# Causal attention loop on eight cores: fillers and the first head's scores move ahead of the values in TensorE's order

**Trace summary.** One profiled execution on the slowest core, in us unless ns is written; L12 is line 12 of the kernel. 1 busy time (PEld: TensorE's weight loads), 2 busy tenths in 40 slices (PEclk: granted clock), 3 DMA queues, 4 the chain that ended last, 5 costly groups with the idle time before them and its releaser, 6 DMA issues.

```text
span 1622.9 us, 55892 instructions; the slowest of 8 cores (1605.2 to 1622.9 us)
## 1 busy us (share of the span) xinstructions
PE 1483.8 (91%) x22978; PEld 749.6 (46%) x22978; DVE 885.0 (55%) x1184; ACT 1386.9 (85%) x1946; POOL 312.8 (19%) x288
## 2 busy tenths in 40 slices
PE   4889999999996899999999999999999999998993
PEld 2344444444333554444554444455555455454541
DVE  6978888887866552212553122464221356666657
ACT  4598887888675899898999999999999988998992
POOL 2224444444564100000110000011000011000000
PEclk9999999999997999999999999999999999999997
DMA  8944334433217212221111221111222020334344
GB/s 207 238 144 136 117 97 153 136 111 111 69 38 177 72 35 61 77 66 64 42 42 53 85 77 61 51 42 42 77 87 77 28 87 23 126 132 157 132 158 157
DMA packets 42952, 155.94 MB, mean 96 GB/s; under 512 B 5456, under 2 KB 7120, under 8 KB 40272
## 3 DMA queue, kind: packets, MB, share of 16 engines
q1 hardware_dynamic: 41696, 144.90, 27.9%
q0 software_dynamic: 1008, 7.47, 2.7%
HBM read 106.86 MB, written 52.95 MB: 98 GB/s over the span
## 4 chain that ended last, share of the span: by engine, by line
PE 74%; DVE 8%; ACT 8%; issue 7%; DMA 2%; DVEq 0%; SPq 0%; POOL 0%; POOLq 0%; ACTq 0%
PE psx L1104 26%; PE psx L950 13%; PE psx L1130 12%; ACT pt L1278 6%; PE psx L1146 6%; PE psx L1083 5%; PE psx L963 2%; PE psx L1011 2%; PE psx L1021 2%; PE psx L1000 1%; DVE rc L1539 1%; DMA xt<-xt 1%; PE psx L980 1%; PE psx L1067 1%; PE psx L1061 1%
## 5 line engine op out<-in xcount | busy, mean ns | idle before, releaser
L1278 ACT ACTIVATE pt<-psx 128x512 bf16<-128x512 f32 (+2 forms) x1306 | 1002.8, 902 | 76.0 <-PE psx L1104 72.3
L1104 PE MATMUL psx<-qr,kt 128*32 128x512 bf16 (+3 forms) x9216 | 752.0, 367 | 26.4 <-issue 11.5
L1104 PEld LDWEIGHTS psx<-qr,kt 128*32 128x32 bf16 x9216 | 304.7, 96 | 346.3 <-issue 240.7
L1130 PE MATMUL psx<-pt,vp 128*32 128x512 bf16 (+3 forms) x4608 | 344.4, 365 | 5.6 <-issue 3.9
L1485 DVE TENSOR_TENSOR rr<-psx,xo 128x512 f32<-128x512 f32 x128 | 87.9, 690 | 387.1 <-PE psx L1083 386.3
L1146 PE MATMUL psx<-pt,vp 128*32 128x512 bf16 (+3 forms) x2304 | 227.9, 365 | 2.7 <-issue 2.7
L1644 POOL TENSOR_TENSOR ps<-px,eb 128x512 bf16<-128x512 f32 x128 | 169.6, 1344 | 180.0 <-ACT px L1247 155.5
L1667 POOL COPY swp<-rc 64x512 f32<-64x512 f32 x31 | 19.5, 630 | 935.8 <-DVE rc L1524 935.8
L1130 PEld LDWEIGHTS psx<-pt,vp 128*32 128x32 bf16 x4608 | 139.7, 97 | 66.3 <-issue 10.8
L1083 PE MATMUL psx<-wo,g 128*32 128x512 bf16 x1792 | 158.8, 387 | 10.6 <-DVE rr L1485 4.7
L950 PE MATMUL psx<-ho,w3g 128*128 128x512 bf16 x512 | 122.0, 384 | 3.7 <-DVE qst L1411 3.6
(11 more groups left out here) (139 smaller groups left out, 1603.6 us busy)
## 6 DMA issues: line engine op xcount, KB each, us to landing
xt<-xt SPq DMA_DIRECT2D x15, 2048.0 KB, 9.9
xo<-x_own SPq DMA_DIRECT2D x32, 512.0 KB, 5.4
r_spill<-rr SPq DMA_DIRECT2D x32, 512.0 KB, 3.3
xo<-r_spill SPq DMA_DIRECT2D x32, 512.0 KB, 4.2
out<-ob SPq DMA_DIRECT2D x32, 512.0 KB, 3.0
q_spill<-qst SPq DMA_DIRECT2D x32, 256.0 KB, 3.0
g_spill<-sg SPq DMA_DIRECT2D x16, 512.0 KB, 3.0
qr<-q_spill SPq DMA_DIRECT2D x32, 256.0 KB, 3.5
```

Source lines behind the costliest of these rows:

```text
L1104: m = e.matmul(PSX[rows, o:o + 512 - c0], lhsT=KT[hh][:, k0:k0 + 32], rhs=QR[m_ % 4][:, hh, c0:512], start=True, stop=not (diag and t == 0))
L1130: m = e.matmul(bank(VB)[32 * c:32 * c + 32, c0:512], lhsT=VP[:, kbs[t], 2 * hh, 32 * half:32 * half + 32], rhs=PT[(2 * d + hh) % 5][:, t, ...
L1278: m = e.activation(out=PT[k % 5][:, part, 0:w], in_=src, func=AF.Exp)
```

**Starting point.**

| what | value |
|---|---|
| median of 3 runs (range) | 1636.07 us (1617.85 to 1682.09) |
| profiled execution, its own time | 1624.42 us |
| its span, slowest core; all cores | 1622.9 us; 1605.2 to 1622.9 us |
| PE busy | 1483.8 us (91%) |
| ACT busy | 1386.9 us (85%) |
| DVE busy | 885.0 us (55%) |
| chain that ended last, by engine | PE 74%, DVE 8%, ACT 8%, issue 7% |
| chain, by line | L1104 scores 26%, L950 13%, L1130 values 12%, L1278 exponentials 6%, L1146 sums 6%, L1083 output pieces 5% |
| exponentials L1278 | x1306, 1002.8 us busy, 76.0 us idle before them, 72.3 of it after L1104 |

**Computes.**

```python
kv = (rmsnorm(kv_lat, kv_a_norm) @ w_kv_b).reshape(B, S, 8, 128)   # k_nope 64, v 64
for each block of 128 queries i:
    s = (q_nope @ k_nope.T + q_pe @ k_pe.T) * 96 ** -0.5
    s = where(key_idx <= q_idx, s, -inf)
    p = softmax(s)
    o = p @ v                                       # (B, S, 512)
y = concat([o, o_b], -1) * silu(gate)               # o_b: sliding-window group
x = x + y @ w_out
return rmsnorm(x, final_norm)
```

**Patch.** Within each pair of slots, after the second head's scores, the fillers and then the next pair's first-head scores are issued, and only then the values and sums. Nothing else differs.

```diff
             for d in range(NS // 2):
                 if 2 * d + 3 < NS:
                     scores(2 * d + 3)
-                products(d)
+                for en in fill[2 * d] + fill[2 * d + 1]:
+                    filler(en)
                 if 2 * d + 4 < NS:
                     scores(2 * d + 4)
+                products(d)
                 sums(d)
-                for en in fill[2 * d] + fill[2 * d + 1]:
-                    filler(en)
             for en in fill[NS]:
                 filler(en)
```

**Forecast.** The prediction took ScalarE to set the pace, TensorE following closely, with 45.6 us of 800 spent waiting for scores to be won. A gain of 10 to 15 us and a 12 us loss summed to about zero: 1629 us, range 1604 to 1656.

**Effect.** Change in run time: +0.79%.

The changed kernel takes 1633.36 us (median of 20 runs) against 1619.73 us (20 runs of the kernel before). The ratio is 1.0079, 95% interval 1.0058 to 1.0100: slower by about 13 us. The profiled execution took 1634.74 us, its span is 1633.2 us; the other cores took 1616.6 us and more.

The account below looks back on a forecast made before the run.

Parts of the forecast that it names:

- zero sum: Whole kernel: 10 to 15 us won and 12 us lost sum to about zero; within 2% had chance 0.81.
- the next pair's filler waits up to 1.5 us for the bank: Chunk boundaries: TensorE stands up to 1.5 us; at half of them, half hidden behind exponentials, 15 x 0.8 = 12 us lost.
- the scores come more evenly and win 10 to 15 us: Some 100 filler bursts and 31 boundaries: longest gap 0.2 us shorter with three fillers or more, 10 to 15 us won.
- the two halves of the move could be weighed apart: Pairs and boundaries: two opposing effects, evener scores (10 to 15 us won) and fillers waiting for the bank (12 us lost).
- at worst the bank wait falls at all 31 boundaries and costs 46 us: Nearly every boundary: ScalarE starved in full, 31 x 1.5 = 46 us, about 1674 us; slower by over 2% had chance 0.11.

**Why the prediction was wrong.**

In what follows a group is four matmuls, about 0.215 us of TensorE; a pair of slots is one step of the attention loop (one `d` of the diff); a filler is other work put between, with one bank that VectorE has to read; a pass is a quarter of the loop, one pair of heads in eight chunks.

I forecast no change, 1629 us, as the difference of a gain of 10 to 15 us and a loss of about 12 us. The kernel became slower by 0.79% (0.58 to 1.00%), about 13 us. The absolute median, 1633.36 us, lay inside the range, but the forecast of a zero sum failed: the loss came at about its forecast size, and no net gain stood against it.

**The main cause.** In the last quarter of the attention loop TensorE's fillers wait for VectorE, which reads their one bank in its own order, behind the accumulators, the reciprocals and the output blocks. The change asks for the bank about 1.1 us (five groups of matmuls at 0.215 us) earlier in each pair of slots and puts the next head's scores, the values and the sums behind that wait; and as the values come later, VectorE itself is later too. In the seventh chunk of that pass a filler waited 3.79 us instead of 2.48, and ScalarE stood 4.60 us instead of 2.56. Over the whole pass the waits of over 0.5 us ahead of fillers rose from 6.0 to 17.7 us, and ScalarE's idle times of over 1 us from 11.4 to 21.9 us. The pass took 290.8 us instead of 280.2; the other three together moved by 1 us. With the old order restored in the last pass alone it took 279.4 us again, and with the old order in 32 of the 544 pairs, the first four of each chunk of that pass, 285.2 us and a ratio of 1.0034. TensorE's waits of over 0.3 us in that pass, whatever they were for, go with it: 13.6 us before, 23.1 with the change, 18.5 with the 32 pairs restored, 13.9 with the whole pass restored. The place of the loss is shown by these runs; that it is the waits, and not the new order of scores and values in that pass as such, is read from the traces. The 5 us that remain with the 32 pairs restored were not isolated. The trace of that kernel has 2.5 us more of waits ahead of fillers than the kernel before, and 2.7 us in which the first values of a chunk wait for the accumulator copy, which neither of the two orders has in that pass.

**That VectorE reads the accumulators before the last pair's fillers, so that the next pair's filler waits up to 1.5 us for the bank**: right in mechanism. The trace shows 1.65 us of it on every core at four of the 31 boundaries, three of them in the last pass, and ScalarE idle for 2.23 us behind one of them. The Trainium skill, TensorE: Matmul & The Clock Gate, section "Architectural detail: the array is 16× 32×32, not 1× 128×128", says that ScalarE's and VectorE's queues are strictly first in, first out; the trace agrees, the filler was complete at 1329.3 us and was read at 1331.33, behind two copies. But the step had the place too narrow. I counted half of 31 boundaries at 0.8 us each; in fact the first three passes show no net loss, and in the last one the waits also come four to five pairs after a boundary, and are longer there. Letting VectorE read those fillers first didn't shorten the last pass (291.9 us), but that run doesn't acquit the wait: TensorE then stood up to 1.9 us in the middle of the same filler, for a reason that the profile doesn't name.

**That the scores come more evenly and win 10 to 15 us**: this is the term that failed; no net gain was measured. In the first three passes the waits ahead of fillers grew by 6.7 us and the time by 1 us, so some 6 us at most (an estimate from these two) were won and used up. I compared the longest stretch for pairs with three fillers or more, and took 1.02 us, the recorded duration of one exponential, for its period. The 544 pairs hold 612 filler groups, and 327 pairs hold exactly one. A pair has two stretches, from one place where TensorE waits for ScalarE to the next, and for one filler they went from 4 and 4 groups to 3 and 5; three fillers or more stand in 28 pairs. The period is shorter than I took it. The chain of the kernel before, core 4, where exponentials follow one another (start, us, line):

```profile
1253.79 0.71 ACT pt L1278
...
1254.69 0.72 ACT pt L1278
...
1255.60 0.73 ACT pt L1278
```

They start 0.90 us apart; over the loop the median distance between the ends of full ones is 0.917 us. Five groups are 1.08 us, four are 0.86 us: with one filler the old order fitted into an exponential and the new one does not. The Trainium skill, ScalarE: Activation LUTs, section "What ACT_TABLE_LOAD costs", says that successive activations overlap by about 93 ns; the trace agrees in kind, with 0.1 us and more between 0.917 and the recorded 1.02. ScalarE's idle time ahead of second-head slots did fall over the loop, 37 to 22 us, but ahead of first-head slots it rose from 31 to 44 us. In the last pass alone it was 17 to 9 us and 9 to 25 us.

**That the two halves of the move could be weighed apart**: they can't. The first head's scores ahead of the values, alone, cost 2.7% (3.2% by the slowest of cores 4 to 7), and the stretch behind them grows to five groups and all fillers; the fillers' move alone costs 1.2% (1.5%); together they balance and cost 0.8%, nearly all of it in the last pass. Neither half alone was foreseen; that the stretch is what ranks the orders is an argument that agrees with these two runs, not one that a run isolated.

**That at worst the bank wait falls at all 31 boundaries and costs 46 us**: it didn't come; four boundaries show the wait.

**What to carry to other kernels.**

Here work with a wait of its own did less harm behind the scores that ScalarE needed next than ahead of them: the last pass held 6.0 us of such waits in the one order and 17.7 us in the other. But scores must not be bought with a lopsided step either, as the order with the scores alone moved ahead cost most. Before such work is moved up, find what frees its buffer, and ask whether that moves up with it; if it hangs on something that stays (here the accumulators of a chunk), the whole advance turns into waiting. And when an order is to be evened out, count groups for the typical step, against the distance at which the pacing engine's instructions follow one another, not against their recorded durations.

**What the runs showed of the hardware.**

A wait can also cost clock. On core 2 of the changed kernel, around the wait of 3.79 us that ended at 1490.21 (stretch, length, TensorE busy, granted clock, DMA share, GB/s):

```profile
1484.00:1486.00 2.00, 1.98 (x36) 1.00 0.41 164
1486.00:1490.00 4.00, 0.42 (x8) 0.87 0.67 264
1490.00:1493.00 3.00, 2.79 (x42) 0.50 0.02 5
...
1496.00:1500.00 4.00, 4.00 (x87) 1.00 0.36 133
```

The clock fell from 2.4 to 1.2 GHz and the scores behind the wait ran at half speed: a group of four filler matmuls was recorded with 0.78 us instead of 0.40, and the next exponential began 2.1 us after VectorE's read instead of 1.2; that is 0.9 of the 2.04 us by which ScalarE stood longer there than on core 1 of the kernel before, which kept the full clock behind its wait of 2.48 us.

The length of the wait alone doesn't decide it. At the same place the clock fell on seven of the eight cores in either kernel, before behind waits of 2.14 or 2.48 us, after behind 3.77 to 3.85 us; on core 1 it fell in neither, though its waits were 2.48 and 3.77 us. Core 5 of the kernel before, whose wait of 2.48 us ended at 1474.47:

```profile
1471.00:1475.30 4.30, 1.82 (x67) 1.00 0.66 262
1475.30:1478.70 3.40, 3.40 (x43) 0.50 0.02 5
```

What the longer waits added is that on cores 2, 3 and 7 the clock fell 0.6 to 1.8 us before the wait had ended (before, at most 0.1 us), and that in chunk 3 it fell right around a wait of 3.19 us on five cores, where waits of at most 1.80 us before were followed by no such fall.

Over all eight cores the clock was at its lower level ten times in the last pass before, 34 us in sum, and sixteen times after, 61 us. That is 3.4 us more per core, and as work at half speed loses half of its time, at most 1.7 us of the 10.6 (an estimate).
